# A hybrid decoder trunk on one core: the four RWKV-7 passes interleaved with one another

### Which function is being tuned?

```python
def wkv7_scan(r, w, k, v, a, bb):            # a = -kk, bb = kk * a; 16 heads, 256 steps
    def step(s, inp):
        r_t, w_t, k_t, v_t, a_t, b_t = inp
        sa = jnp.einsum("bhvk,bhk->bhv", s, a_t)
        s = s * w_t[:, :, None, :] + sa[..., None] * b_t[:, :, None, :] + v_t[..., None] * k_t[:, :, None, :]
        return s, jnp.einsum("bhvk,bhk->bhv", s, r_t)
...
y = (y - mean) * lax.rsqrt(var + RWKV_GN_EPS)
...
y = y + jnp.sum(r * k * r_k.astype(F32), axis=-1, keepdims=True) * v      # the bonus
```

### What does the change do?

Each pass begins the next one while it is still in its solve: scores against `bt`, their masking and the first inverses of pass p+1 (`bar_scores`, `take_bar`, `set_pairs`, `turn_inverse`, `take_turned`) are issued inside pass p, with second copies of `bar` and `XT`. Bonus sums, turned tokens and scores against `kt` are issued inside the levels 0 to 2 of their own pass. The outputs are issued in parts during the solve. The products for `kt` and `bt` move from VectorE to GpSimd, the key scores are copied by ScalarE and masked in place by GpSimd (`affine_select`), and ScalarE takes the copies of `us` and of the outputs. The right-hand sides of both chunks are formed at once, and the state's part is added to the second by VectorE. The two semaphores of a level's products become one. The core of the diff:

```diff
+        late = Arena(arena, ARENA, xbc_at + KD * T)
+        bar = [rb.take(2, NT, 2, P) for _ in range(2)] + [late.take(2, NT, 2, P) for _ in range(2)]
         X = [rb.take(NT * 2, HD) for _ in range(2)]
         XE = [rb.take(NT * 2, HD) for _ in range(2)]
-        XT = [rb.take(NT * 2, HD) for _ in range(4)][0:2]
+        XT = [rb.take(NT * 2, HD) for _ in range(4)]
         TX = [rb.take(NT * 2, HD) for _ in range(4)][0:2]
-        vtok = [rb.take(NT, P) for _ in range(2)]
-        ktok = [rb.take(P) for _ in range(2)]
-        btk = [rb.take(P) for _ in range(2)]
+        tok = [rb.take(4, P) for _ in range(2)]
+        vtok = [x[:, 0:NT] for x in tok]
+        ktok = [x[:, NT] for x in tok]
+        btk = [x[:, NT + 1] for x in tok]
         ar = [x.take(NT, 2, P) for x in (rh, rh, ra, ra)]
         kt = [x.take(NT, P) for x in (rh, rh, ra, ra)]
...
+            for x in (bar[2], bar[3], bar[0]):
                 pool.memset(x, 0.0)
             pool.wait_ge(S("kk_ready"), 1)
             for x in (bar[1], TX[0], TX[1]):
                 pool.memset(x, 0.0)
+            def reset_inverse(pair):
+                if pair >= 2:
+                    pool.wait_ge(S("solved"), 2 * (pair - 1))
+                for w in range(2):
+                    pool.tensor_copy(XT[2 * (pair % 2) + w], bc(halves[:, 11:12, :], 4, HD)).then_inc(S("x_reset"), 1)
+            def decayed_keys(j):
+                w, n4 = j % 2, j % 4
+                flat = "p c t -> p (c t)"
+                pool.wait_ge(S("decay_exp"), j + 1)
+                pool.tensor_tensor(bt[n4].rearrange(flat), agate[:, j, :], e2[w].rearrange(flat), ALU.mult)
+                pool.tensor_tensor(kt[n4].rearrange(flat), kp[w], e2[w].rearrange(flat), ALU.mult)
+                pool.drain()
+                pool.tensor_tensor(bt[n4].rearrange(flat), bt[n4].rearrange(flat), kk[:, j, :], ALU.mult)
+                pool.drain().then_inc(S("decayed"), 1)
+            def mask_keys(pair, w):
+                v = kar[w].rearrange("p h c a t -> p (h c) a t")
+                pool.wait_ge(S("kar_raw"), 2 * pair + w + 1)
+                pool.affine_select(v, v, [[0, 2 * NT], [1, 2], [1, P]], ALU.is_gt, 0.0, base=0,
+                                   channel_multiplier=-1).then_inc(S("kar_ready"), 1)
+            reset_inverse(0)
+            pool.drain()
+            pool.wait_ge(S("projected"), 2 * (Z_CHUNKS + CONV_CHUNKS + RWKV_CHUNKS))
+            for w in range(2):
+                decayed_keys(w)
             for pair in range(KD // 2):
+                more = pair < KD // 2 - 1
+                if more:
+                    reset_inverse(pair + 1)
+                mask_keys(pair, 0)
+                if more:
+                    decayed_keys(2 * pair + 2)
+                mask_keys(pair, 1)
                 pool.drain()
                 for w in range(2):
-                    pool.wait_ge(S(f"x_level{w}"), pair * 11 + 11)
-                    pool.tensor_copy(XE[w][HD:P], XT[w][HD:P]).then_inc(S(f"xe_ready{w}"), 1)
+                    pool.wait_ge(S("x_level"), pair * 22 + 18 + 2 * w + 2)
+                    pool.tensor_copy(XE[w][HD:P], XT[2 * (pair % 2) + w][HD:P]).then_inc(S("xe_low"), 1)
                 pool.drain()
+                if more:
+                    decayed_keys(2 * pair + 3)
...
+            def bar_scores(pair, w):
...
+                pe.wait_ge(S("ar_ready"), j + 1)
+                pe.wait_ge(S("decayed"), j + 1)
+                if j:
+                    pe.wait_ge(S("bar_ready"), j)
+                if pair and w == 0:
+                    pe.wait_ge(S("kar_raw"), 2 * pair)
...
+                        i = pe.matmul(ps[:, 3 + 4 * hh, c * 2 * P:(c + 1) * 2 * P], bt[n4][q, c, :],
+                                      ar[n4][q, c].rearrange("p a b -> p (a b)"), start=True, stop=True)
+                i.then_inc(S("bar_scores"), 1)
...
+            def turn_inverse(pair, w):
+                xt = XT[2 * (pair % 2) + w]
+                pe.wait_ge(S("bar_ready"), 2 * pair + 2)
+                pe.wait_ge(S("xt_pairs"), 2 * pair + w + 1)
...
+                        i = pe.matmul(ps[q, 3 + 4 * w, m * HD:(m + 1) * HD], xt[q, m, :], ident[q, q], start=True,
+                                      stop=True, skip_group_check=True)
+                i.then_inc(S("x_turned"), 1)
...
+            def bonus_sums():
...
+                    i = pe.matmul(ps[:, 0, w * T:(w + 1) * T], head_sum[:], tmp[w], start=True, stop=True)
+                i.then_inc(S("bonus_out"), 1)
...
+            def tokens(pair, w):
...
+                for c in range(NT):
+                    pe.transpose(ps[:, 3 + 4 * w, c * P:(c + 1) * P], vv[:, j, c * P:(c + 1) * P], ident[:])
+                pe.transpose(ps[:, 3 + 4 * w, 2 * P:3 * P], kt[j % 4][:, 0, :], ident[:])
+                pe.transpose(ps[:, 3 + 4 * w, 3 * P:4 * P], bt[j % 4][:, 0, :], ident[:]).then_inc(S("tok_out"), 1)
...
+            def kar_scores(pair, w):
...
+                if w == 0:
+                    pe.wait_ge(S("bonus_done"), 2 * pair + 2)
+                else:
+                    pe.wait_ge(S("tok_ready"), 2 * pair + 2)
...
+                        i = pe.matmul(ps[:, 3 * w + 4 * hh, c * 2 * P:(c + 1) * 2 * P], kt[n4][q, c, :],
+                                      ar[n4][q, c].rearrange("p a b -> p (a b)"), start=True, stop=True)
+                i.then_inc(S("kar_scores"), 1)
...
+            def levels(pair):
...
+                    if n == 0:
+                        bonus_sums()
+                        tokens(pair, 0)
+                    elif n == 1:
+                        tokens(pair, 1)
+                        kar_scores(pair, 0)
+                    elif n == 2:
+                        kar_scores(pair, 1)
...
+            def last_level(pair):
...
+                if pair < pairs - 1:
+                    bar_scores(pair + 1, 0)
...
+            def solve(pair):
...
+                def corrections(w, c, bank):
...
+                    i.then_inc(S("u_out"), 1)
...
+                def outputs(w, c, part):
...
+                    for hh, q in enumerate(sides):
+                        x, y = ((vtok[w][:, c, q], kar[w][:, hh, c, 1, :]),
+                                (us[w][:, hh, c, :], bar[2 * (pair % 2) + w][:, hh, c, 1, :]),
+                                (s0T[w][q, :], ar[n4][q, c, 1, :]))[part]
+                        i = pe.matmul(ps[q, 4 * w + 2, c * P:(c + 1) * P], x, y, start=part == 0, stop=part == 1,
...
+                    return i
...
                 for w in range(2):
...
+                    pe.wait_ge(S("kar_ready"), 2 * pair + w + 1)
+                    for hh, q in enumerate(sides):
+                        for c in range(NT):
+                            i = pe.matmul(ps[:, 4 * w, (NT * hh + c) * HD:(NT * hh + c + 1) * HD],
+                                          kar[w][:, hh, c, 0, :], vtok[w][:, c, q], start=True, stop=True)
+                    i.then_inc(S("rhs_out"), 1)
+                if more:
+                    bar_scores(pair + 1, 1)
+                for w in range(2):
+                    pe.wait_ge(S("rhs_in"), 4 * pair + w + 1)
+                    pe.wait_ge(S("xe_top"), 2 * pair + w + 1)
+                    pe.wait_ge(S("xe_low"), 2 * pair + w + 1)
+                    corrections(w, 0, 4 * w + 1)
+                for w in range(2):
+                    outputs(w, 0, 0)
+                for w in range(2):
+                    pe.wait_ge(S("us_ready"), 4 * pair + w + 1)
+                    for hh, q in enumerate(sides):
+                        o = ps[q, 4 * w + 1, 2 * HD:3 * HD]
+                        pe.matmul(o, ktok[w][:, q], vtok[w][:, 0, q], start=True, stop=False, skip_group_check=True)
+                        i = pe.matmul(o, btk[w][:, q], us[w][:, hh, 0, :], start=False, stop=True,
+                                      skip_group_check=True)
+                    i.then_inc(S("state_out"), 1)
+                for w in range(2):
+                    outputs(w, 0, 1)
+                    outputs(w, 1, 0)
+                for w in range(2):
+                    n4 = (2 * pair + w) % 4
+                    pe.wait_ge(S("s0_ready"), 2 * pair + w + 1)
+                    for hh, q in enumerate(sides):
+                        i = pe.matmul(ps[:, 4 * w + hh, 4 * HD:5 * HD], ar[n4][q, 1, 0, :], s0T[w][q, :], start=True,
+                                      stop=True)
+                    i.then_inc(S("rhs_out"), 1)
+                for w in range(2):
+                    outputs(w, 1, 2)
+                if more:
+                    turn_inverse(pair + 1, 0)
+                for w in range(2):
+                    pe.wait_ge(S("rhs_in"), 4 * pair + 2 + w + 1)
+                    corrections(w, 1, 4 * w)
+                if more:
+                    turn_inverse(pair + 1, 1)
+                for w in range(2):
+                    pe.wait_ge(S("us_ready"), 4 * pair + 2 + w + 1)
```

(200 more changed lines are left out.)

202 lines of the change are left out of this document (55 added, 147 removed).

### What did one profiled run look like?

How to read it: one execution, slowest core, us unless ns; L and a number is a source line. 1 busy time by engine, 2 the same in 40 slices (tenths; PEclk the granted TensorE clock), 3 DMA queues, 4 the chain that set the end, 5 groups by cost and what they waited for, 6 DMA issues and landing times.

```text
span 1625.1 us, 19969 instructions
## 1 busy us (share of the span) xinstructions
PE 1163.2 (72%) x8558; PEld 681.8 (42%) x8558; DVE 416.2 (26%) x1093; ACT 176.6 (11%) x427; POOL 33.0 (2%) x96
## 2 busy tenths in 40 slices
PE   6999996889896756655565566978556566565655
PEld 6887885778743312212221224754322122122211
DVE  1354677555333201001100101161510010011000
ACT  2223112111101000000000001141100000000000
POOL 5000000000000000000000000000000000000000
PEclk9999997787898877878877787958778778778778
DMA  6642401001038699999999998330499999999996
GB/s 144 206 148 62 127 27 53 2 2 54 9 152 358 287 429 426 426 428 426 427 427 427 427 415 310 120 144 0 165 426 428 427 426 428 428 425 427 428 426 246
DMA packets 87907, 452.77 MB, mean 279 GB/s; under 512 B 18269, under 2 KB 50183, under 8 KB 66311
## 3 DMA queue, kind: packets, MB, share of 16 engines
q1 hardware_dynamic: 87815, 451.44, 68.6%
HBM read 450.37 MB, written 1.05 MB: 278 GB/s over the span
## 4 chain that ended last, share of the span: by engine, by line
PE 44%; DMA 39%; DVE 8%; SPq 4%; DVEq 2%; issue 2%; ACT 1%; ACTq 0%
DMA arena<-in_moe_w_gate 14%; DMA arena<-in_moe_w_down 14%; DMA arena<-in_moe_w_up 11%; PE ps L996 8%; PE ps L601 6%; PE ps L751 5%; PE ps L638 5%; PE ps L1028 3%; PE ps L1005 2%; SPq L309 2%; PE ps L819 1%; PE ps L891 1%; SPq L387 1%; PE ps L824 1%; PE ps L809 1%
## 5 line engine op out<-in xcount | busy, mean ns | idle before, releaser
L996 PE MATMUL ps<-arena 128*32 128x512 f32 x1792 | 258.2, 740 | 241.1 <-DMA arena<-in_moe_w_gate 145.9
L996 PEld LDWEIGHTS ps<-arena 128*32 128x32 f32 x1792 | 70.7, 132 | 427.5 <-issue 427.5
L1028 PE MATMUL ps<-arena 128*32 128x512 f32 x896 | 129.0, 740 | 88.8 <-DMA arena<-in_moe_w_down 88.8
L1808 DVE TENSOR_TENSOR arena<-arena,ps 128x512 f32<-128x512 f32 x16 | 11.0, 688 | 521.7 <-PE ps L996 503.5
L601 PE MATMUL ps<-arena 128*128 128x256 f32 x576 | 131.8, 393 | 2.7 <-DVE arena L1341 1.6
L601 PEld LDWEIGHTS ps<-arena 128*128 128x128 f32 x576 | 113.7, 198 | 20.5 <-DVE arena L1341 2.4
L1028 PEld LDWEIGHTS ps<-arena 128*32 128x32 f32 x896 | 35.4, 133 | 173.1 <-issue 173.1
L638 PE MATMUL ps<-arena 128*128 128x256 f32 x416 | 93.0, 380 | 2.1 <-DVE arena L1398 1.4
L751 PE MATMUL ps<-arena 128*128 128x512 f32 x192 | 84.7, 601 | 0.5 <-DVE arena L1867 0.5
L638 PEld LDWEIGHTS ps<-arena 128*128 128x128 f32 x416 | 78.6, 190 | 15.0 <-issue 3.6
L922 PE MATMUL ps<-arena 128*128 128x128 f32 x512 | 65.7, 290 | 12.1 <-DVE arena L1753 12.1
(11 more groups left out here) (343 smaller groups left out, 1203.3 us busy)
## 6 DMA issues: line engine op xcount, KB each, us to landing
arena<-in_moe_w_gate SPq DMA_DIRECT2D x64, 2048.0 KB, 21.8
arena<-in_moe_w_up SPq DMA_DIRECT2D x64, 2048.0 KB, 20.4
arena<-in_moe_w_down SPq DMA_DIRECT2D x64, 2048.0 KB, 20.1
arena<-in_e_w_in SPq DMA_DIRECT2D x25, 1024.0 KB, 5.5
arena<-in_e_w_out SPq DMA_DIRECT2D x4, 2048.0 KB, 8.2
arena<-in_o_w_in SPq DMA_DIRECT2D x6, 1024.0 KB, 12.2
arena<-in_o_w_out SPq DMA_DIRECT2D x2, 2048.0 KB, 10.7
h<-in_x SPq DMA_DIRECT2D x1, 1024.0 KB, 5.2
```

Source lines behind the costliest of these rows:

```text
L996: strips_together(kind, block, lambda q, k, half, w, start, stop: pe.matmul(ps[32 * q:32 * q + 32, 4 + kind, :], xg[:, k, q * SLOTS:(q + 1 ...
L1028: strips_together(2, block, lambda q, k, half, w, start, stop: pe.matmul(ps[32 * q:32 * q + 32, 6 + half, :], hidT[:, k, q * SLOTS:(q + 1) ...
```

### How long did it take before?

| | before |
|---|---|
| median of 3 runs (lowest to highest) | 1622.05 us (1621.02 to 1628.59) |
| the profiled execution's own time | 1626.94 us |
| its span | 1625.1 us |
| TensorE / VectorE / ScalarE / GpSimd busy | 72% / 26% / 11% / 2% |
| granted TensorE clock, mean | 0.831 of full speed |

### What was predicted before the run?

It took the four RWKV passes, about 190 us, to hold back the expert loads behind them. Net 34 + 3 + 14 - 16 - 3 = 32 us, with some 6 of clock 38, gave 1584 us, range 1567 to 1600.

### Did it help?

| | before | after |
|---|---|---|
| median of the runs timed together | 1624.94 us | 1578.58 us |
| lowest to highest | 1621.02 to 1628.59 us | 1574.52 to 1579.7 us |
| the profiled execution's own time, its span | 1626.94, 1625.1 us | 1579.7, 1577.9 us |
| granted TensorE clock, mean | 0.831 | 0.848 |
| the four passes end at | 444.3 us | 393.8 us |

The account below looks back on a forecast made before the run.

Parts of the forecast that it names:

- What the passes save reaches the end nearly one for one: Behind the four RWKV passes: expert weight loads start only once the output projection allows, so savings should reach the end.
- The part ahead of the levels falls away in passes two to four, 34 us, and 3 us in the first: Tokens, scores and masks: 11.5 us removed from each of passes two to four; the first keeps some 8 us, saving 3.
- Work added to the levels, 16 us: Token, bonus and key-score matmuls inside the levels, where TensorE has nothing free: about 4 us a pass, 16 in all.
- The solve gains 14 us by the outputs in parts and loses 3 by the next pass's work, 11 net: Per pass, 3.5 of 4.9 us of outputs vanish into solve waits; next scores and inverse add about 1 us.
- Some 6 us for a better clock, a guess: Passes: some 6 us more if a denser TensorE is granted more than its 0.78 of clock.
- The sum, 38 us: Whole kernel: 34 + 3 + 14 - 16 - 3 = 32 us, and some 6 more for the clock.
- GpSimd could have turned it round at 4 us an operation: Strongest way to the other side: masks and products of 4 us stop TensorE every solve, about 1632 us; slower 0.03.

### Why was the prediction right, and what it mis-sized?

The time was foreseen at 1584 us and came out at 1578.6, within the stated 1567 to 1600, and faster as said. The main cause of the 46 us is that TensorE no longer waits for VectorE in the passes, and so also keeps its full clock. From the first copy of outputs of pass one to the last of pass four the kernel took 143.2 us before and 97.5 after. TensorE's idle time in this stretch fell from 17.4 to 1.1 us, and its busy time from 125.8 to 96.4 us, for nearly the same work. It had run 54.0 us of it at half the clock and now runs none; half of that, 27 us, is what the full clock gives by an estimate, and is the larger part of the gain. That waits bring the clock down was tried both ways: pauses put into the changed kernel lowered it, and idle matmuls in the waits of the kernel before raised it.

Of the parts that were taken out one at a time, the largest is the start of each pass inside the solve of the one before: with that part alone taken out the kernel took 1599.0 us, 20.4 of the 46. Outputs put back into one block cost 7.2 us (5.6 in the stretch above). The tokens, bonus sums and key scores put back ahead of the levels cost 3.3 us, which is within the noise of the times (0.8 in the stretch above).

- **What the passes save reaches the end nearly one for one.** Right: the passes end 50.5 us earlier, the first expert transfer on the chain begins 50.5 us earlier, and the span is 47.2 us shorter.
- **The part ahead of the levels falls away in passes two to four, 34 us, and 3 us in the first.** Right: 38.0 us in all, 33.6 and 4.4. The work itself did not go; it stands in the levels and the solve.
- **Work added to the levels, 16 us.** Measured 10.1. TensorE filled the levels before too, so it did cost; but part of the old levels ran at half the clock (0.91 on average in the third pass, 1.00 after), which paid some of it back. So 16 us was not far off for the work, and 10.1 is partly the clock.
- **The solve gains 14 us by the outputs in parts and loses 3 by the next pass's work, 11 net.** This is the step that failed: it gained 21.2 us (the last level counted in). The old last level and solve of the third pass took 20.4 us at a mean clock of 0.59, the new one 14.0 us at 1.00 although it holds more work. An output matmul took 427 ns on average before and 277 to 279 ns at the full clock. Read at half speed, the 4.9 us block of outputs looked like 3.5 us to hide; putting it back costs 1.9 us a pass. The next pass's matmuls cost more than foreseen: its scores and first inverse take 3.2 us of TensorE's chain in the third pass, where 1 us was to show. What turned the sum is the clock: these four stages held 43.5 us at half the clock before and none after, half of which is 21.8 us by an estimate.
- **Some 6 us for a better clock, a guess.** Too small. With the order of before untouched and its waits filled by idle matmuls, the kernel took 1612.6 us beside 1623.8. These 11 us are a lower bound, for the idle matmuls took 7.7 us more than the waits that they filled; TensorE's other work took 21.1 us less. For the change itself the estimate is the 27 us above. It is not a term beside the others: it lies in the stages, in the solve above all.
- **The sum, 38 us.** By stages, 38.0 - 10.1 + 21.2 = 49.1 us, 1.4 more as the passes begin earlier, and 3.3 lost behind them: 47.2 us of span. The forecast was 32 us of work moved and 6 of clock, where the clock is the larger part, so some of the closeness is luck: misses of 5.9 us in the levels and 10.2 in the solve stood against the 6 us counted apart and the 3.3 lost behind.
- **GpSimd could have turned it round at 4 us an operation.** It did not come near (the kernel after, groups by line: busy us, mean ns, idle before):

```profile
L578 POOL TENSOR_SCALAR_AFFINE_SELECT arena<-arena 128x1024 f32<-128x1024 f32 x8 | 9.0, 1127 | 66.5 <-ACT arena L1336 66.5
L570 POOL TENSOR_TENSOR arena<-arena 128x256 f32<-128x256 f32 x8 | 6.4, 798 | 0.0
```

A mask takes 1.1 us and a product 0.8. The same product took VectorE 0.42 us, so it became 1.9 times as long, and yet no wait of TensorE in the levels or the solve ends at GpSimd. Ahead of the first pass TensorE does wait for it, 10.0 us, as it waited 9.7 us for VectorE before. The Trainium skill, "GPSIMD Engine Reference", section "Elementwise — side-by-side cycle accounting", has a two-input addition over 2,048 elements 1.96 times slower than on VectorE; the trace agrees, with 1.9 times at 256 elements.

A pause costs more than its length here: three of 3.3 us (9.8 in all) ahead of the levels made the passes 17.1 us longer, and took the granted clock from 1.00 to 0.91 in the pass behind the first; idle matmuls of 12.9 us in the same place made them 12.6 us longer, with the clock at 1.00. The Trainium skill, "TensorE: Matmul & The Clock Gate", section "HAM oscillation — how this bites in real kernels", describes a matmul loop that falls back to the slow clock at every wait for data, and puts the cost at half of the time so spent. The pause agrees (7.3 us beyond itself, for 17.1 us at half speed), and so does filling the waits of the kernel before (21.1 us less of TensorE's other work, for 45.7 us less at half speed).

Open: the three parts put back one at a time cost 20.4, 7.2 and 3.3 us, 31 of the 46, and the two smaller ones are near the noise of the times. The rest was not put back by itself: the first pass's 4.4 us, the key masks and copies that left VectorE, the products on GpSimd, the second right-hand side formed ahead, and what the clock adds when several waits open together.

### What carries over to other kernels?

Where TensorE is nearly always busy and still granted less than its full clock, count the time at half speed before sizing a reordering: durations read there shrink when the waits go, so the work that is moved looks dearer than it will be, and the gain that the clock brings stands in no row. Remove first the wait that recurs with every pass, by starting the next pass's masks while the last one is still being solved; the placing of work in stretches that TensorE fills anyway matters little. If an order can't be changed, idle matmuls in the waits are worth a try: here they gave 11 us, a quarter of the gain, with some of them longer than the waits.

### What did the runs show of the hardware?

- Short waits went with a lower clock. With the scores, masks and first inverse back at each pass's own start, each of passes two to four had three listed waits of 0.3 to 1.5 us, and its mean clock was 0.87 to 0.92, where it is 1.00 without them (passes two and three):

```profile
295.20:335.80 40.60, 36.69 (x706) 32.10 (x706) 21.85 (x70) 12.23 (x38) 8.41 (x12) 0.92 0.01 3
335.80:376.00 40.20, 36.57 (x698) 32.10 (x696) 21.86 (x70) 11.27 (x34) 8.40 (x12) 0.87 0.16 54
```

- Extra work made a kernel faster: 27 idle matmuls a pass, with nothing else changed, took 11 us off it: from the first pass's outputs to the fourth's, TensorE's other work fell from 125.8 to 104.7 us, as its mean clock there rose from 0.81 to 0.97.
